# Issuing the down weights of the experts from ScalarE's queue

### Which function is being tuned?

```python
N_EXPERTS, TOP_K, D_EXPERT = 32, 4, 1024
def moe_ffn(h, w_router, b_router, w_gu, b_gu, w_down, b_down):
    ...
    def expert_block(args):
        tok, g, e = args
        xb = xt[tok]
        hb = clamped_swiglu(xb @ w_gu[e] + b_gu[e])     # w_gu[e]: 1024 x 2048
        yb = hb @ w_down[e] + b_down[e]                 # w_down[e]: 1024 x 1024
        return yb * g[:, None].astype(yb.dtype)
    ...
# then the residual sum and the last rms_norm
```

### Which lines change?

The units of down weights that are loaded in one transfer (unit 15 and later, not in the buffer of two halves, and not the two of the last expert) are issued by ScalarE, on its own DMA queue. ScalarE does so right behind the weighting of an expert m, for all such units that go into a buffer freed between the last down unit of expert m-1 and the last of expert m: in general dn 1 of expert m+1 and dn 0 of expert m+2. All other units stay with SyncE, in the order as before. The bookkeeping of which unit lies in which buffer and of the semaphore counts is worked out ahead, for both engines.

```diff
+        def by_act(name):
+            return name[0] == "dn" and name in whole and name[1] < NE
...
             for d in range(len(PAIRS), len(doubles)):
                 before = doubles[d - len(PAIRS)][0]
-                if WHOLE_FROM <= d < len(doubles) - 2:
-                    q.wait_ge(*used(before, 1))
-                    load_whole(doubles[d][0], doubles[d][1].rearrange("p j n -> p (j n)"), d % len(PAIRS))
+                if WHOLE_FROM <= d < len(doubles) - LAST_HALVED:
+                    if not by_act(doubles[d][0]):
+                        q.wait_ge(*used(before, 1))
+                        load_whole(e, doubles[d][0], doubles[d][1].rearrange("p j n -> p (j n)"))
                 else:
...
+            def load_downs(m):
+                free_to = names.index(("dn", m, 1)) + len(PAIRS)
+                free_from = names.index(("dn", m - 1, 1)) + len(PAIRS) if m else 0
+                for d, (name, src) in enumerate(doubles):
+                    if by_act(name) and free_from < d <= free_to:
+                        q.wait_ge(*used(names[d - len(PAIRS)], 1))
+                        load_whole(e, name, src.rearrange("p j n -> p (j n)"))
...
                 if n:
                     weighted(q, n - 1)
+                    load_downs(n - 1)
```

More of the change, by code:

```diff
@@ L582, in hybrid_moe_program @@
                  ("last0", "last1"), ("high0", "high1"), ("high2", "front"), ("h_hi", "small"))
-        APART = PAIRS.index(("memn", "tok"))
+        APART, WHOLE_FROM, LAST_HALVED = PAIRS.index(("memn", "tok")), 15, 2
         assert all(ring[b] == ring[a] + SLOT for i, (a, b) in enumerate(PAIRS) if i != APART)
@@ L587, in hybrid_moe_program, with load_whole, used @@
         pair_in = [[Done(sem(f"pair{i}{h}_landed"), 16) for h in "ab"] for i in range(len(PAIRS))]
-        pair_of, whole = {}, set()
-        WHOLE_FROM = 15
+        pair_of, whole, landing_of, landings = {}, set(), {}, {}
+        doubles = []
+        for n in range(NE + 1):
+            for r in range(4):
+                if n < NE:
+                    doubles.append((("gu", n, r), w_gu[n, r * 256:(r + 1) * 256, :].rearrange("(p j) n -> p j n", j=2)))
+                if n and r >= 2:
+                    doubles.append((("dn", n - 1, r - 2), w_dn[n - 1, (r - 2) * 512:(r - 1) * 512, :]
+                                    .rearrange("(p j k) n -> p j (k n)", j=2, k=2)))
+        names = [name for name, _ in doubles] + [name for i in range(OVER) for name in
+                                                 [("gu", NE + i, r) for r in range(4)] + [("dn", NE + i, v) for v in range(2)]]
+        for d, name in enumerate(names):
+            i = pair_of[name] = d % len(PAIRS)
+            is_whole = i != APART and d >= WHOLE_FROM and not len(doubles) - LAST_HALVED <= d < len(doubles)
+            if is_whole:
+                whole.add(name)
+            for j in range(1 if is_whole else 2):
+                landings[i, j] = landings.get((i, j), 0) + 1
+                landing_of[name, j] = landings[i, j]
+        def load_whole(e, name, src):
+            i = pair_of[name]
+            if i == APART:
+                for j in range(2):
+                    e.dma_start(half_of_pair(i, j), src[:, j * SLOT:(j + 1) * SLOT]).then_inc(pair_in[i][j].handle, 16)
+                return
+            e.dma_start(pair_f[i], src).then_inc(pair_in[i][0].handle, 16)
+        def used(name, j):
+            kind, n, r = name
+            return engines_of(n)[0][kind, n, 2 * r + j]
+        def by_act(name):
+            return name[0] == "dn" and name in whole and name[1] < NE
         def half_of_pair(i, j):
@@ L597, in half_landed @@
         def half_landed(name, j):
-            return pair_in[pair_of.get(name, 0)][0 if name in whole else j][("half", name, 0 if name in whole else j)]
+            if name in whole:
+                j = 0
+            done = pair_in[pair_of.get(name, 0)][j]
+            return done, 16 * landing_of.get((name, j), 0)
         def full_of(name):
@@ L1440, in sync_program @@
                           "high1": (pe, ("co", 2)), "high2": (pe, ("co", 3))}
[L1441 to L1448, removed]
             def load_half(d, j):
                 name, src = doubles[d]
-                i = pair_of[name] = d % len(PAIRS)
+                i = pair_of[name]
                 view = half_of_pair(i, j)
                 if name == ("dn", NE - 1, 1) and j == 1:
-                    for k, done in enumerate((half_in.step("half"), pair_in[i][j].step("half", name, j))):
+                    for k, done in enumerate((half_in.step("half"), (pair_in[i][j].handle, 16))):
                         e.dma_start(view[:, k * D:(k + 1) * D], src[:, j, k * D:(k + 1) * D]).then_inc(*done)
                 else:
[L1458 to L1472, removed]
+                    e.dma_start(view, src[:, j, :]).then_inc(pair_in[i][j].handle, 16)
             for slot in ("late4", "late5", "ring0", "ring1", "ring2", "memx", "memn", "memt", "tok", "ring3", "last0", "high0",
@@ L1497, in sync_program @@
                 o.wait_ge(*over_dve["owners"])
-                names = [name for name, _ in doubles]
+                at_name = len(doubles)
                 for i in range(OVER):
@@ L1507, in sync_program @@
                             src = w_dn[bass.ds(own, 1), (r - 4) * 512:(r - 3) * 512, :].rearrange("o (p j) n -> p (o j n)", j=4)
-                        o.wait_ge(*used(names[-len(PAIRS)], 1))
-                        load_whole(name, src, len(names) % len(PAIRS))
-                        names.append(name)
+                        o.wait_ge(*used(names[at_name - len(PAIRS)], 1))
+                        load_whole(e, name, src)
+                        at_name += 1
             outv = out[0].rearrange("(t p) d -> p t d", p=P)
```

### What does the profiler show before the change?

How to read it: one execution, slowest core, us unless ns; L and a number is a source line. 1 busy time by engine, 2 the same in 40 slices (tenths; PEclk the granted TensorE clock), 3 DMA queues, 4 the chain that set the end, 5 groups by cost and what they waited for, 6 DMA issues and landing times.

```text
span 1671.8 us, 23076 instructions
## 1 busy us (share of the span) xinstructions
PE 1569.7 (94%) x9950; PEld 1037.0 (62%) x9950; DVE 749.1 (45%) x1340; ACT 484.8 (29%) x837; POOL 183.2 (11%) x208
## 2 busy tenths in 40 slices
PE   7999999999999999999999998898898988989886
PEld 6998899999999999984444433333333333333332
DVE  6898787978884789642121211121211212111121
ACT  4345566455544554550110100010000101001011
POOL 1101102505540041020000000000000000000000
PEclk9999999999999999999999999999999999999999
DMA  9766555456655536779999999999999999999996
GB/s 240 191 186 173 149 136 177 161 168 183 193 180 179 191 116 212 248 296 392 430 430 429 430 430 429 429 430 430 429 431 430 430 430 429 430 429 430 430 428 270
DMA packets 172906, 528.19 MB, mean 316 GB/s; under 512 B 15985, under 2 KB 134158, under 8 KB 143742
## 3 DMA queue, kind: packets, MB, share of 16 engines
q1 hardware_dynamic: 168720, 519.25, 79.2%
q0 software_dynamic: 3152, 6.63, 2.1%
q10 hardware_dynamic: 926, 0.77, 0.3%
HBM read 524.99 MB, written 1.62 MB: 315 GB/s over the span
## 4 chain that ended last, share of the span: by engine, by line
PE 56%; DMA 34%; DVE 7%; ACT 2%; issue 1%; SPq 0%; DVEq 0%; ACTq 0%
PE bank L665 55%; DMA pair<-in_w_down 19%; DMA pair<-in_w_gu 14%; DVE slot_ring_r L2164 1%; DMA slot_ring<-in_w_in 1%; DVE h_sb L2172 1%; PE bank L1239 0%; ACT high_r L1699 0%; DVE conv L2172 0%; DVE stat L2382 0%; DVE rstd L2206 0%; DVE stat L2609 0%; ACT score_fox L1699 0%; ACT score_swa L1699 0%; DVE h_lo_r L2164 0%
## 5 line engine op out<-in xcount | busy, mean ns | idle before, releaser
L665 PE MATMUL bank<-pair,xg 128*64 128x512 f32 x1960 | 448.2, 603 | 35.9 <-DMA pair<-in_w_gu 35.4
L665 PEld LDWEIGHTS bank<-pair,xg 128*64 128x64 f32 x1960 | 133.4, 138 | 307.2 <-issue 236.2
L665 PE MATMUL bank<-h_hi_r,high_r 128*128 128x256 f32 x1000 | 285.2, 285 | 4.5 <-DVE h_lo_r L2164 3.9
L665 PE MATMUL bank<-h_lo_r,high_r 128*128 128x256 f32 x1000 | 281.1, 281 | 0.0
L2164 DVE TENSOR_TENSOR slot_ring_r<-slot_ring,high_r 128x1024 fp32r<-128x1024 f32 x198 | 248.9, 1299 | 67.3 <-ACT high_r L1699 64.9
L665 PE MATMUL bank<-h_hi_r,slot_ring_r 128*128 128x256 f32 x952 | 267.7, 281 | 0.0
L665 PE MATMUL bank<-pair,hbT 128*64 128x512 f32 x944 | 215.1, 595 | 35.6 <-DMA pair<-in_w_down 35.6
L2168 DVE TENSOR_SCALAR ga<-bank 128x512 f32<-128x512 f32 x32 | 22.1, 692 | 480.6 <-PE bank L665 480.6
L1699 ACT ACTIVATE high_r<-slot_ring 128x1024 fp32r<-128x1024 f32 x198 | 197.9, 1051 | 60.5 <-PE bank L665 42.2
L665 PEld LDWEIGHTS bank<-h_hi_r,high_r 128*128 128x128 f32 x1000 | 189.0, 189 | 9.0 <-DVE h_lo_r L2164 7.1
L665 PEld LDWEIGHTS bank<-h_lo_r,high_r 128*128 128x128 f32 x1000 | 189.3, 189 | 0.1
(11 more groups left out here) (427 smaller groups left out, 2345.2 us busy)
## 6 DMA issues: line engine op xcount, KB each, us to landing
pair<-in_w_gu SPq DMA_DIRECT2D x107, 2048.0 KB, 40.0
pair<-in_w_down SPq DMA_DIRECT2D x49, 2048.0 KB, 38.8
slot_ring<-in_w_in SPq DMA_DIRECT2D x36, 1024.0 KB, 5.0
pair<-in_w_gu SPq DMA_DIRECT2D x31, 1024.0 KB, 8.5
slot_ring<-in_w_up SPq DMA_DIRECT2D x44, 512.0 KB, 4.7
pair<-in_w_down SPq DMA_DIRECT2D x19, 1024.0 KB, 37.1
slot_ring<-in_w_down SPq DMA_DIRECT2D x11, 1024.0 KB, 4.8
apart<-in_w_gu SPq DMA_DIRECT2D x11, 1024.0 KB, 41.1
```

What stands on the lines that cost most here:

```text
L665: return e.matmul(o, lhs, rhs, start=start, stop=stop, skip_group_check=True)
```

### How long did it take before?

| | |
|---|---|
| time, median of 3 | 1675.15 us (1675.13 to 1675.55) |
| the profiled execution: its own time, its span | 1673.59 us, 1671.8 us |
| busy: TensorE (PE), VectorE, ScalarE | 94%, 45%, 29% of the span |
| chain that ended last, by engine | PE 56%, DMA 34%, VectorE 7%, ScalarE 2% |
| moved by DMA | 528.19 MB, mean 316 GB/s |
| DMA queue q1 (SyncE's) | 519.25 MB, 79.2% of 16 engines' span |

### What did the forecast say?

The prediction took the kernel as bound by expert-weight transfer from about 750 us to the end, at 429 to 430 GB/s. It summed 1675.15 + 3.7 (end) + 0.5 (ramp) = 1679.3 us, range 1671 to 1685.

### What happened to the run time?

Run time stayed within half a per cent, up by 0.37%.

The changed kernel takes 1681.66 us (median of 6 runs, 1680.35 to 1683.83) against 1675.35 us before (6 runs, 1674.70 to 1676.85): ratio 1.0037, interval 1.0027 to 1.0048. That is 6.3 us slower. The profiled executions lie further apart, 1680.1 us of span against 1671.8; 2.0 us of that are already there when TensorE begins the first expert (750.92 us before, 752.91 after), ahead of everything that the change touches. The times in the timelines are as recorded; where two kernels are compared, the text takes this offset off.

The account below looks back on a forecast made before the run.

Parts of the forecast that it names:

- the path counted at the end: Last expert: expert 30's down unit lands ahead, expert 31's last gate-and-up unit near 1648.05, hidden values turned at 1655.35, not 1651.66.
- the steady stage: Long stretch of expert-weight transfers: some six units stay in flight, the rate stays at 430 GB/s, cost 0 us.
- the strongest way to the other side: Over the 900 us stage, alternating queues hide packet gaps: rate 0.8% higher, 7 us back, about 1672 us; faster outcome's chance 0.20.
- The term for the end: At expert 31, the last down products wait for later-turned hidden values; they and all behind them slip: +3.7 us.
- The term for the start of the experts: Ramp near 800 us: first two moved units issued late with few others queued, 0 to 3 us idle DMA, +0.5 us.

### Why the prediction held, and where it was off

The measured 1681.66 us lies in the forecast range of 1671 to 1685, slower as forecast, and the cause is of the kind forecast: the order in which the last weights arrive. The size was forecast as 4.2 us (3.7 at the end, 0.5 at the start of the experts) and measured as 6.3. Both terms were too small, and the path counted at the end was not the one that TensorE took, so that 1679.3 us came as near as it did is in part luck.

The main cause: the two down units of expert 30, issued together on ScalarE's queue, share the DMA engines with the gate-and-up units of expert 31 that SyncE had issued earlier, and delay them. TensorE must have those units first, for expert 31's hidden values, on which the last down products wait. With only these two units moved the kernel took 1.0038 times the time of before (1.0025 to 1.0052): gate-and-up units 2 and 3 of expert 31 landed 9.1 and 5.5 us later than before, though they had been issued as early, the last transfer of all landed 0.6 us later, and the hidden values were turned (transposed for the down products) 6.3 us later. With only these two units put back the ratio of the changed kernel fell from 1.0037 to 1.0009 (1.0000 to 1.0018).

- That the steady stage would cost nothing was right. With the first four and the last two of the 49 moved units issued by SyncE again and 43 left on ScalarE's queue, the ratio was 1.0000 (0.9991 to 1.0009), and the DMA moved 430 GB/s from 1000 to 1600 us before and after the change. The Trainium skill (DMA: Bandwidth & Descriptors, "Issuing engines are not separate DMA queues") says that transfers run on the same 16 DMA engines and interleave, whichever engine issued them. The trace agrees: the DMA share stands at 1.01 in both kernels.
- That two queues might raise the rate, named as the strongest way to the other side, did not come true, by the same rows. The full rate that the forecast put from about 750 us on stands only from about 790: from 750 to 790 us the kernel before moved 388 to 393 GB/s.
- The term for the end was too small, and its path another: +3.7 us forecast. Putting the two units of expert 30 back gave 4.7 us by the ratios; moving them alone cost 0.0038 of the time, 6.4 us (4.2 to 8.7). The intervals don't tell these two apart. The forecast let one down unit pass and took gate-and-up unit 3 of expert 31 as the one that comes later, by one unit. In the trace two down units share the engines at once, and the long wait stands one step earlier, at gate-and-up unit 2: 5.87 us of idle time before 1643.71, after which TensorE works 16.35 us without a wait for a transfer to the turn. At that point four units of TensorE's work were still to do, where before the last one was waited for at 1648.07 and 3.65 us of work lay behind it. Gate-and-up unit 3 was late as well, but landed 0.8 us before TensorE came to it.
- Behind the wrong path lies a miscount of the buffers. The forecast had a moved unit issued two or three units later than before, and counted one down unit of expert 30 at the end. In fact both down units of an expert are issued together, behind the weighting of the expert before, five and three units later than before the change.
- Inside that end the slower clock was not foreseen, but it is not shown to cost time. After 5.87 us without work the late unit took 6.02 us instead of 3.65, at a granted clock of 0.61 between 1643 and 1650, near the lower (1.2 GHz) of its two levels of 1.2 and 2.4 GHz. Filling the wait with 20 matmuls kept the clock at 1.00 and the unit at 3.65 us, but TensorE then waited for the next gate-and-up unit, and the hidden values were turned at 1658.36 us against 1658.32 in the changed kernel beside it. In the times (1.0025 against 1.0039, intervals overlapping) a gain is not shown either.
- The term for the start of the experts was forecast as 0.5 us out of 0 to 3. That the DMA dips there is shown: 371 GB/s instead of 420 from 780 to 800 us, and 416 with the first four moved units issued by SyncE again. What it costs is less sure: the medians with and without these units moved, the end put back in both, differ by 2.1 us, and the ratios 1.0037 and 1.0027 give 1.7 us, but in each pair the intervals overlap.

So most of the 6.3 us is the end, about 4.7 us, and the rest, 1.7 to 2.1 us, the start. The parts need not add up: in the traces, counted from TensorE's first product of an expert to the end of the span, the change adds 6.3 us, the two last units alone 6.2, the change without them 2.5, the change without the first four units 5.4, and the change without both ends 1.0. Why the end costs more alone than on top of the start in these traces stays open.

### What carries over to other kernels?

Where one in-order queue keeps the DMA engines full, as here at 430 GB/s, a second queue didn't move the bytes faster; it changed their order, and what it let through early made something else late. In these runs that was free in the steady stage, where both queues had units issued well ahead. It was paid where the stream ends, since what was let through was needed after what it delayed, and, less surely, where it begins, since the issue now waited for more while few transfers were queued. Before moving loads to another queue, write down for the last few units which one each product needs, in which order they land, and how much work stands behind the last one waited for. Keeping the first four and the last two moved units in the old queue brought the time back to that of before, and no lower.

### What did the runs show of the hardware?

- Two queues share the DMA engines, and a later issue on the second one lands among earlier ones on the first: both down units of expert 30, issued on ScalarE's queue at 1628.05 within 0.82 us, landed 14.4 and 22.7 us after their issue, where a down unit behind the others in one queue took 38.8 us (median). One 2 MB unit alone needs 2097152 bytes / 430 GB/s = 4.88 us. The Trainium skill (DMA: Bandwidth & Descriptors, "Queues, rings and completion order") says that each engine goes round-robin between the queues that have work. By that, two units that take turns with the other queue would land after about 2 x 4.88 = 9.8 us and 4 x 4.88 = 19.5 us, an estimate. The trace agrees only roughly: the measured landings lie 4.6 and 3.2 us above it, and no run here takes these apart.
- The same bytes at the same rate, with TensorE's waits for the weights bunched together, went with a lower clock. From 1000 to 1600 us TensorE waited 62.3 us in 58 waits of at most 2.1 us before the change, and 57.9 us in 24 waits of at most 6.1 us after it; it was granted 0.99 and then 0.96, and its busy time rose from 537.23 to 542.02 us. That cost nothing there: with both ends put back the clock was 0.96 in this stretch as well, and the ratio 1.0000 (0.9991 to 1.0009).
